# Retention and gated-MLP decoder: the sample's outer products leave TensorE

## The edit

Four things are done at once.

1. The sample's outer product leaves TensorE. ScalarE writes v of a head (16 x 512, bf16) to a scratch tensor in HBM, SyncE's queue reads one row of it back into all 128 partitions (`load_v`, ring of three), ScalarE decays the state in place, and VectorE adds k (a column for each partition, `kTs`, from two more transposes of the sample's k, which for the first head come ahead of its first update) times v in two halves. `sample_key` and `outer` are gone.
2. The scores of all but the last block's four chunks go to bank Z.
3. The tiles R, `lgb`, `lbb` and `gvs` change places, so that R0 and R1 are loaded one chunk step before the last block, and R2 and R3 after it; the first two slabs of layer 2 and its small weights are loaded later.
4. The last head's sample output is finished two chunks later between the layers, and two flushes of transposes come later in the MLP.

```diff
+    vscr = nc.dram_tensor("vscr", [H, NS, 512], BF16).ap()
...
-        R = [at(f"R{i}", p0 + 4096 * i, [128, D], F32) for i in range(4)]
+        R = [at(f"R{i}", p0 + 4096 * ((i + 2) % 4), [128, D], F32) for i in range(4)]
...
-        vsb = [at(f"vsb{i}", b0 + 9792 + 1024 * i, [128, 512], BF16) for i in range(2)]
-        kmb = [at(f"kmb{i}", b0 + 11840 + 512 * i, [128, 256], BF16) for i in range(2)]
+        vbc = [at(f"vbc{i}", b0 + 9792 + 1024 * i, [128, 512], BF16) for i in range(3)]
+        vsb = at("vsb", b0 + 20608, [NS, 512], BF16)
+        kTs = [at(f"kTs{i}", b0 + 21632 + 128 * i, [128, 2, NS], F32) for i in range(2)]
...
-        lgb = at("lgb", p0, [NS, D], F32)
-        lbb = at("lbb", p0 + 4096, [NS, D], F32)
-        gvs = at("gvs", p0 + 8192, [NS, 2048], F32)
+        lgb = at("lgb", p0 + 8192, [NS, D], F32)
+        lbb = at("lbb", p0 + 12288, [NS, D], F32)
+        gvs = at("gvs", p0, [NS, 2048], F32)
...
-                pt, free = take(('sc', g), X)
+                pt, free = take(('sc', g), X if g >= NG - NCH else Z)
...
-            def outer(w):
-                h = w // NS
-                (p0, free0), (p1, free1) = take(('su', w), X), take(('su', w), Y)
-                need((km_pool, w + 1))
-                need((sp_act, 3 * h + 2))
-                held(pe.matmul(p0, kmb[w % 2][:, 0:128], vsb[h % 2][:], start=True, stop=True), free0)
-                held(pe.matmul(p1, kmb[w % 2][:, 128:256], vsb[h % 2][:], start=True, stop=True), free1).then_inc(su_full, 1)
...
-                            proj(n, order(n)[2 * c], {5: (km_pool, g + 1), 6: (qs_pool, n_qs(g))})
+                            proj(n, order(n)[2 * c], {6: (qs_pool, n_qs(g))})
...
-                        outer(g)
...
-                        sample_T(('q', n // 4), qkb[n // 4 % 2], 2, (qkb_dve, n // 4 + 1))
+                        sample_T(('q', n // 4), qkb[n // 4 % 2], 4, (qkb_dve, n // 4 + 1))
...
-                if tc == 7:
+                if tc == 9:
                     sample_T(('g', 3), gts, 4, (sgt_pool, 4))
-                if tc == 8:
+                if tc == 10:
                     need((strn_dve, strn_no[('g', 3)] + 1))
                     sample_out(0, gTs, 12, RING + (PO,))
-                if tc == 11:
+                if tc == 13:
                     sample_T(('x', 0), xsb, 8, (sxb_act, 1))
                 if tc == 10:
...
-                        if hf == 0 and s == 0 and j in (1, 3):
-                            flush(14 + j // 2)
+                        if hf == 0 and s == 0 and j in (3, 5):
+                            flush(14 + j // 4)
...
+            def sample_decay(w):
+                s = stu[w % 4][:]
+                act.activation(s, s, AF.Copy, scale=g1[w // NS])._wait_ge(st_ld[w % 4], 16 * (w // 4 + 1)).then_inc(dec_act, 1)
...
+                        if h > 0:
+                            act.wait_ge(vs_st, 16 * h)
+                        act.activation(vsb[:], src, AF.Copy).then_inc(sp_act, 1)
...
+                act.wait_ge(sp_act, 3 * h + 2)
+                act.dma_start(out=vscr[h], in_=vsb[:]).then_inc(vs_st, 16)
...
+                    if 0 <= g + 1 < NG:
+                        sample_decay(g + 1)
...
-                dve.tensor_tensor(scb[g % 2][:], bank[X][:, 0:128], mask[:, g // 16, :], ALU.mult)._wait_ge(sc_full, g + 1).then_inc(sc_dve, 1)
+                dve.tensor_tensor(scb[g % 2][:], bank[home[('sc', g)]][:, 0:128], mask[:, g // 16, :], ALU.mult)._wait_ge(sc_full, g + 1).then_inc(sc_dve, 1)
...
-                s = stu[w % 4][:].rearrange("p a b -> p (a b)")
-                dve.wait_ge(su_full, w + 1)
-                dve.scalar_tensor_tensor(s, s, g1[w // NS], pair, ALU.mult, ALU.add)._wait_ge(st_ld[w % 4], 16 * (w // 4 + 1)).then_inc(ss_dve, 1)
+                h, u = divmod(w, NS)
+                if u == 0:
+                    dve.wait_ge(kTs_dve, h + 1)
+                dve.wait_ge(vb_ld[w % 3], 16 * (w // 3 + 1))
+                dve.wait_ge(dec_act, w + 1)
+                for dt in range(2):
+                    s = stu[w % 4][:, dt, :]
+                    ins = dve.scalar_tensor_tensor(s, vbc[w % 3][:], kTs[h % 2][:, dt, u:u + 1], s, ALU.mult, ALU.add)
+                ins.then_inc(ss_dve, 1)
...
-                dve.tensor_copy(qTs[:], v3(bankb[Z][:, 0:2 * NS], 2))._wait_ge(strn_full, no + 1).then_inc(strn_dve, 1)
+                dve.tensor_scalar(kTs[h % 2][:], v3(bankb[Z][:, 2 * NS:4 * NS], 2), 1.0 / 16.0, None, ALU.mult)._wait_ge(strn_full, no + 1).then_inc(kTs_dve, 1)
+                dve.tensor_copy(qTs[:], v3(bankb[Z][:, 0:2 * NS], 2)).then_inc(strn_dve, 1)
...
+                    if n == 1 and c == 0:
+                        sample_q(0)
                     if g >= 0:
                         sample_state(g)
...
-                    if n == 1 and c == 0 or n % 4 == 0 and 0 < n < NU and c == 3:
+                    if n % 4 == 0 and 0 < n < NU and c == 3:
                         sample_q(n // 4)
...
-            def sample_key(w):
-                if w == 0:
-                    pool.wait_ge(sc_ld, 48)
-                h, u = divmod(w, NS)
-                if w >= 2:
-                    pool.wait_ge(su_full, w - 1)
-                pool.tensor_scalar(kmb[w % 2][0:NS, :], qkb[h % 2][:, 256:512], dk16[:, u:u + 1], 1.0, ALU.mult, ALU.mult)._wait_ge(qkb_dve, h + 1).then_inc(km_pool, 1)
...
-                        sample_key(g + 1)
...
-                    if c == 1 and n % 4 == 0 and n > 0:
+                    if c == 1 and n % 4 == 0 and 0 < n < NU:
...
-            load_slab(17)
...
+                if tc in (6, 8):
+                    load_slab(13 + tc // 2)
             for hf in range(2):
                 s0 = 16 + 16 * hf
-                for i in range(2, 9):
+                for i in range(2, 8):
                     load_slab(s0 + i)
...
+                load_slab(s0 + 8)
...
+            def load_v(w):
+                if w >= NG:
+                    return
+                h, u = divmod(w, NS)
+                if w >= 3:
+                    sp.wait_ge(ss_dve, w - 2)
+                sp.wait_ge(vs_st, 16 * (h + 1))
+                sp.dma_start(out=vbc[w % 3][:], in_=vscr[h, u].partition_broadcast(128)).then_inc(vb_ld[w % 3], 16)
...
+                        load_R(0)
+                        load_R(1)
                         load_ln(0)
+                    if n == NU and c == 0:
+                        sp.wait_ge(po_full, 4 * (NU - 1))
                         load_R(2)
                         load_R(3)
-                    if n == NU and c == 0:
-                        sp.wait_ge(po_full, 4 * (NU - 1))
-                        load_R(0)
-                        load_R(1)
+                    if g == 0:
+                        load_v(0)
+                        load_v(1)
                     load_state(g + 3)
+                    load_v(g + 2)
                     if g > 1:
...
+                if tc == 6:
                     sp.wait_ge(po_full, NG)
                     sp.dma_start(out=wsTf[:], in_=v3(di['wsT'], 8)).then_inc(set_ld, 16)
...
```

More of the change, by code:

```diff
@@ L55, in _consts @@
     c['dmask'] = dm.reshape(128, NS * NS)
-    c['dk16'] = (np.eye(NS, dtype=f32) / 16.0)
     gl = [float(np.exp(f32(128.0) * lg[h])) for h in range(H)]
@@ L64 @@
     'cosT': [128, T], 'sinT': [128, T], 'cs_s': [NS, 128], 'sn_s': [NS, 128], 'causal': [128, 128],
-    'dmask': [128, NS * NS], 'dk16': [NS, NS],
+    'dmask': [128, NS * NS],
 }
@@ L148, in build_program @@
         csn = at("csn", b0, [NS, 256], F32)
-        dk16 = at("dk16", b0 + 1024, [NS, 16], F32)
         dmk = at("dmk", b0 + 1088, [128, NS, NS], BF16)
@@ L214, in build_program @@
         xs_ld = sem("xs_ld")
+        vs_st = sem("vs_st")
+        vb_ld = [sem(f"vb_ld{i}") for i in range(3)]
         st_ld = [sem(f"st_ld{i}") for i in range(4)]
@@ L227, in build_program @@
         sp_full = sem("sp_full")
-        su_full = sem("su_full")
         spos_full = sem("spos_full")
@@ L251, in build_program @@
         s1_act = sem("s1_act")
+        dec_act = sem("dec_act")
         son_act = sem("son_act")
@@ L264, in build_program @@
         qTm_dve = sem("qTm_dve")
+        kTs_dve = sem("kTs_dve")
         strn_dve = sem("strn_dve")
@@ L293, in build_program @@
         yt_pool = sem("yt_pool")
-        km_pool = sem("km_pool")
-        zero_pool = sem("zero_pool")
         srstd_pool = sem("srstd_pool")
@@ L375, in bank_read @@
                 return sp_act, 3 * a[0] + 3 if a[0] < H else 2 * a[0] + H + 2
-            done = {'sg': sg_act, 'sc': sc_dve, 'kT': kd_act, 'pu': s_dve, 'su': ss_dve, 'po': on_act,
+            done = {'sg': sg_act, 'sc': sc_dve, 'kT': kd_act, 'pu': s_dve, 'po': on_act,
                     'spos': sop_dve, 'sy': sy_dve, 'fl': fl_act, 'set': set_dve}[k]
@@ L822, in scalar_program @@
                     sample_normal(3)
-                if tc == 10:
+                if tc == 12:
```

(12 more changed lines are left out.)

## The program it belongs to

```python
def _retention_block(q, k, v, s0, lg):
    ...
    scores = jnp.einsum('bihd,bjhd->bhij', q, k) * decay[None]
    o = jnp.einsum('bhij,bjhe->bihe', scores, v)
    o = o + jnp.einsum('bihd,bhde->bihe', q, s0) * cross[None, :, :, None]
    k_dec = k * ...
    s1 = jnp.exp(L * lg)[None, :, None, None] * s0 + jnp.einsum('bjhd,bjhe->bhde', k_dec, v)
    return o, s1
# sample: L = 1, so s1 = exp(lg) * s0 + outer(k, v); o = q @ s1
# then: group norm, SiLU gate, w_out, x <- LayerNorm(ALPHA * x + mixer(x))
# layer 2: u, v, g = split(x @ w_in); y = gelu(u) * (ws @ LN(gelu(v)) + b) * silu(g); y @ w_out
```

## Baseline

| what | value |
|---|---|
| time, median of 3 runs | 1207.88 us (1203.39 to 1210.01) |
| the profiled execution's own time | 1203.98 us |
| its span, slowest core | 1202.4 us |
| busy: TensorE matmuls, VectorE, ScalarE, GpSimd | 90%, 63%, 37%, 44% |
| moved by DMA | 187.97 MB, 156 GB/s |

### Profiler output for the unedited kernel

The page is one execution under the profiler, slowest core; times in us unless marked ns, Lnnn a source line. Parts: engine busy times, 40 slices in busy tenths (PEclk is TensorE's granted clock), DMA queues, the critical chain, the costliest instruction groups (busy, mean ns, idle before and its releaser), DMA issues.

```text
span 1202.4 us, 16516 instructions; the slowest of 8 cores (1188.7 to 1202.4 us)
## 1 busy us (share of the span) xinstructions
PE 1080.9 (90%) x5501; PEld 491.3 (41%) x5610; DVE 754.6 (63%) x1150; ACT 446.2 (37%) x651; POOL 529.2 (44%) x707
## 2 busy tenths in 40 slices
PE   4599998999899989859868989999999997999996
PEld 1244443444344434324323444444444443444442
DVE  1166666666666666837558756655567638655587
ACT  0255565655556556424212243333300322433200
POOL 4066666665666566625222212433332106543332
PEclk9889999999999999999989999999999998999998
DMA  9969897579766886998877779444453843343322
GB/s 155 200 181 232 209 252 195 180 192 236 205 195 184 214 205 201 174 242 166 189 192 164 187 145 182 94 71 71 71 124 139 153 79 71 76 75 62 79 103 110
DMA packets 103061, 187.97 MB, mean 156 GB/s; under 512 B 40112, under 2 KB 48592, under 8 KB 96560
## 3 DMA queue, kind: packets, MB, share of 16 engines
q1 hardware_dynamic: 77072, 98.69, 30.0%
q0 software_dynamic: 8496, 54.66, 28.5%
q10 hardware_dynamic: 17408, 33.56, 7.7%
HBM read 172.14 MB, written 61.01 MB: 194 GB/s over the span
## 4 chain that ended last, share of the span: by engine, by line
PE 71%; DVE 10%; DMA 8%; issue 5%; POOL 4%; SPq 1%; ACT 1%; DVEq 0%; ACTq 0%; POOLq 0%
PE ps L685 17%; PE ps L551 10%; PE ps L641 9%; PE ps L434 9%; PE ps L432 7%; PE ps L445 7%; DMA sb_stu<-st 3%; DMA sb_R<-x 2%; PE ps L484 2%; DMA sb_slab<-w 2%; DVE sb_ropet L913 2%; PE ps L473 2%; DVE sb_R L988 1%; DVE sb_lstt L989 1%; POOL sb_lmvt L1171 1%
## 5 line engine op out<-in xcount | busy, mean ns | idle before, releaser
L685 PE MATMUL ps<-sb_XT,sb_slab 128*128 128x512 bf16 x998 | 231.1, 381 | 14.4 <-ACT sb_gvs L844 9.3
L685 PEld LDWEIGHTS ps<-sb_XT,sb_slab 128*128 128x128 bf16 x1024 | 98.1, 98 | 122.6 <-ACT sb_gvs L844 9.8
L1327 POOL TENSOR_TENSOR sb_YT<-sb_gelu,sb_mixt 128x512 bf16<-128x512 f32 x64 | 81.2, 1270 | 139.4 <-DVE sb_mixt L1132 131.9
L432 PE MATMUL ps<-sb_XT,sb_slab 128*128 128x512 bf16 x498 | 123.3, 389 | 16.1 <-DMA sb_slab<-w 12.0
L434 PE MATMUL ps<-sb_slab,sb_XT 128*128 128x512 bf16 x498 | 125.1, 393 | 4.4 <-DMA sb_slab<-w 3.3
L926 DVE SCALAR_TENSOR_TENSOR sb_stu<-sb_stu,ps 128x1024 f32<-128x1024 f32 x64 | 78.0, 1219 | 75.3 <-PE ps L516 56.1
L445 PE MATMUL ps<-sb_slab,sb_XT 128*128 128x512 bf16 x495 | 122.0, 387 | 0.8
L551 PE MATMUL ps<-sb_slab,sb_gTi 128*128 128x512 bf16 x498 | 116.3, 387 | 5.1 <-DMA sb_gTi<-gscr 2.9
L741 ACT ACTIVATE sb_s1b<-sb_stu 128x1024 bf16<-128x1024 f32 x64 | 67.6, 1057 | 134.1 <-DVE sb_stu L926 132.8
L551 PE MATMUL ps<-sb_slab,sb_YT 128*128 128x512 bf16 x502 | 110.7, 379 | 4.7 <-DVE sb_tanh L1143 2.4
L641 PE MATMUL ps<-sb_slab,sb_XT 128*128 128x512 bf16 x500 | 112.1, 382 | 1.7 <-DVE sb_R L988 1.1
(11 more groups left out here) (153 smaller groups left out, 1735.3 us busy)
## 6 DMA issues: line engine op xcount, KB each, us to landing
sb_slab<-w POOLq DMA_DIRECT2D x47, 1024.0 KB, 13.3
sb_stu<-st SPq DMA_DIRECT2D x64, 512.0 KB, 6.5
ss<-sb_stu ACTq DMA_DIRECT2D x64, 512.0 KB, 5.5
gscr<-sb_gt SPq DMA_DIRECT2D x64, 128.0 KB, 6.4
sb_R<-x SPq DMA_DIRECT2D x16, 512.0 KB, 5.4
x1scr<-sb_R SPq DMA_DIRECT2D x16, 512.0 KB, 4.1
sb_R<-x1scr SPq DMA_DIRECT2D x16, 512.0 KB, 4.1
y<-sb_R SPq DMA_DIRECT2D x16, 512.0 KB, 2.7
```

What stands on the lines that cost most here:

```text
L432: ins = pe.matmul(pt, col[s % 6][:, i, k, :], XT[:, b, k, :], start=(k == 0), stop=(k == 7))
L685: ins = pe.matmul(pt, col[sl % 6][:, t, k, :], XT[:, 2 * hf + bl, k, :], start=(k == 0), stop=(k == 7))
L1327: pool.tensor_tensor(YT[:, 4 * u[1] + u[2], 512 * u[3]:512 * u[3] + 512], gelu[q % 3][:], mixt[q % 2][:], ALU.mult).then_inc(yt_pool, 1)
```

## On the chip

Run time went up by 1.9%.

| | before | after |
|---|---|---|
| time, median | 1205.64 us | 1230.17 us |
| runs of the changed kernel that count | | 1227.09, 1228.42, 1231.92 us |
| ratio after / before | | 1.0192, 95% interval 1.014 to 1.0245 |
| the profiled execution's own time | 1203.98 us | 1227.09 us |
| its spans over the 8 cores | 1188.7 to 1202.4 us | 1202.2 to 1225.5 us |

The change makes the kernel 1.9% slower.

A forecast was written before the change was run, and what follows sets the result against it. The prediction took TensorE to bound 80 to 500 us. It summed -35 us (stage), +5 (v spread), +2 (start) and -18 (between layers) to -46 us, giving 1162 us, range 1140 to 1192.

The forecast's parts named there:

- Two matmuls of 0.21 us leave each unit, 27 us in 64 units.: Retention stage: taking the two outer-product matmuls off TensorE's chain saves 0.42 us a unit, 27 us over 64 units.
- The unit of 7.4 us: From 80 to 500 us, one prompt chunk with one sample state takes about 7.4 us, with TensorE issuing almost without gap.
- The scores in a bank of their own give 8 us.: Retention stage: the update's 11.3 us of waits behind the scores' mask go, counted as 8 since the next wait moves up.
- VectorE's 1.22 us becomes two halves of about 0.7.: Sample state update in each unit: VectorE's one instruction of 1.22 us becomes two of about 0.7 us, with room to spare.
- The other engines have room: ScalarE 5.4 us in a unit of 6.8.: Retention stage: ScalarE gains a decay priced like the 1.06 us cast, reaching about 5.4 us in a unit of 6.8.
- The v loads cost 5 us in the stage.: Retention stage: spreading v adds 128 KB a unit, DMA engines go to about 90% busy, and 5 us are lost.
- the way to lose: Slower, chance 0.08: v loads hold VectorE 1 us in each of 64 units, 20 us at start and between layers; 1239 us.
- The start costs 2 us.: Kernel start: v's store and load in series hold VectorE longer, but TensorE runs on until its projection banks fill; +2 us.
- Between the layers 18 us are given back.: Between the layers: earlier loads of R and a later last head save 18 of 15.9 us load and 11.5 us transposes.

## Review

### Why the prediction was wrong

The prediction was 1162 us (1140 to 1192), faster with a chance of 0.86; the kernel took 1230.17 us, against 1205.64 before. The main cause: taking the sample's outer products off TensorE did free it, but put VectorE's slower update and ScalarE's new decay into a serial round that ends in `kd`, the decayed key that TensorE's next state update needs. In about every second unit (one chunk step with one sample state) this round is longer than TensorE's work, and the loads of v stand right behind as the next bound. With everything of the change but that move, units 4 to 56 (52 of the 64, mean of the cores) took 384.4 us and the kernel 1172.0 us; with it, 431.7 and 1228.4. Of these 47.3 us, 14.5 went with the v loads (417.2 us without them), and 32.8 are the round's.

What the move brought was also taken away on the chip piece by piece, in kernels of which some leave out the right v rows and so only tell the time. From the changed kernel's 431.7 us, letting the sample update read a PSUM bank in the place of v gave 18.5 us; putting the decay behind `kd` gave 20.1 on the four cores that can be compared; both gave 32.8, and both with the v loads left out 70.6, down to 361.1 us, so that only TensorE's relief was left. The granted clock of TensorE (as a share of its full 2.4 GHz) went the same way, 0.95 to 0.97 over 100 to 440 us in the changed kernel and 1.00 in this last one, so each gain holds some clock as well; but the round shows at a clock of 1.00 too, where on core 7 a plain pair of units takes 15.55 us in the changed kernel, 14.26 with the outer products left on TensorE, and 13.39 in the last one.

Point by point:

- "Two matmuls of 0.21 us leave each unit, 27 us in 64 units." The size was right. Between the kernel with the outer products on TensorE (384.4 us) and the one with neither the long round nor the v loads (361.1 us) lie 23.3 us in 52 units, 0.45 us a unit against 0.42 worked out, and a plain pair of units takes 13.39 us for 14.26, 0.43 a unit. The changed kernel did not get to use them, as TensorE waited 65.4 us for `kd`. The unit of 7.4 us was put a little short: 397.4 us are 7.64 a unit in the kernel before.
- "The scores in a bank of their own give 8 us." Right in kind, too low: the kernel with the outer products left on TensorE ran units 4 to 56 in 384.4 and not 397.4 us, 13.0 less. Part of that is the granted clock, 1.00 where it was 0.98 or 0.99.
- "VectorE's 1.22 us becomes two halves of about 0.7." This is the first step that failed. The half does take 0.74 us, but only with nothing in its way. The old update read one input from SBUF and one from PSUM and took 1201 to 1223 ns whatever GpSimd did; the new one reads both v and the state from SBUF, and of its 128 halves on the slowest core the shortest took 733 ns, the median one 1161 and the longest 1761. The engines hold each other up in turn, as the changed kernel's timeline shows (core 7; start, duration; first GpSimd, then VectorE):

```profile
299.54 1.71 POOL L1202 TENSOR_TENSOR sb_kT<-sb_ropet,sb_ropet 128x512 bf16<-128x512 f32 x1
301.21 1.12 POOL L1211 TENSOR_TENSOR sb_qs<-sb_qT,sb_cross 128x256 bf16<-128x256 bf16 x1
```

```profile
298.46 3.33 DVE L929 SCALAR_TENSOR_TENSOR sb_stu<-sb_vbc,sb_kTs,sb_stu 128x512 f32<-128x512 bf16 x2
301.72 0.68 DVE L878 BATCH_NORM_STATS2 sb_stt<-ps 128x6 f32<-128x512 f32 x1
```

  Two halves took 3.33 us there, and GpSimd's second rope product 1.71 us where the first, of the same size, takes 1.27. Over the eight cores every half with no GpSimd instruction beside it, 196 of 1024, took 732 to 753 ns. With v read from a PSUM bank instead, the halves took 744 ns and GpSimd's product with q (`qs`) 675 ns in the place of 1103. The Trainium skill, in "SBUF — State Buffer" under "Who interferes with whom", says that a VectorE instruction with two SBUF inputs contends with a GpSimd instruction that reads SBUF, and that one with at most one SBUF input does not, outside the modes in which VectorE uses two ports. Both traces agree, with up to 1761 ns beside GpSimd on the slowest core on the one side and 734 to 752 on the other.
- "The other engines have room: ScalarE 5.4 us in a unit of 6.8." The load was about right and the conclusion wrong. ScalarE was busy 253 us of 400 in the stage (core 4, 8.26 us a unit, so about 5.2 us), and over the whole span it was 41% and VectorE 66%, yet TensorE waited for ScalarE, 27 times and 52.8 us between 100 and 500 us on the slowest core, since each engine takes its work in order and the work of one unit hands on from engine to engine: state update 1.22 us, sample update 2.3 in the mean and 3.4 in the units with waits, cast 1.06, decay 1.04, `kd` 0.47, and TensorE's next update. This round the prediction did not add up. The decay was priced well (1044 ns against 1057) and placed badly: it does not depend on the cast, but stands behind it and ahead of `kd`. Moving it alone took the time from 1228.4 to 1216.3 us.
- "The v loads cost 5 us in the stage." Too low. They cost 14.5 us in units 4 to 56 in the changed kernel (417.2 us without them), VectorE's waits for v being 15.0 us in the run, and 19 us in the whole time (1209.2 us without them). With the round shortened by both edits these waits grew to 52.2 us, and leaving the loads out gave 37.8 us more. The prediction had named them as the way to lose, at 1 us in each of 64 units and 20 us at the start and between the layers, and put the time at 1239 us for it. That this lies near the 1230.17 measured is in the main luck: the loads took 14.5 us of 52 units and not 52, and the larger part, the round, was not in it.
- "The start costs 2 us." It cost 6.1. In the first unit `kd` stood behind the first state's decay, which waited for its load: one wait of 19.3 us. With the decay behind `kd` the first state update starts at 42.8 and not at 60.1 us, but VectorE then waits 17.1 us for v (core 4), and unit 4 comes only 1.9 us earlier (cores 4 to 7).
- "Between the layers 18 us are given back." It was 9.8 us up to the MLP, so the term was too high. On the slowest core VectorE still waited 23.4 us for loads of R (the tiles of the residual), against 29.6 on the slowest core before. The wait for the sample's gated transposes, 9.2 to 12.2 us on the eight cores, did go, but one for ScalarE's copy of the activations out of the same bank grew from 1.5 to 4.6 us to 13.9 to 21.5. The changed kernel, waits of TensorE on core 7, 500 to 760 us:

```profile
PE ps L412 <- ACT sb_XT L782: 21.5, 3, 13.1
```

  The same wait stood, with 19.2 us, in the kernel that left the outer products on TensorE, so it is not the move's. The loads of R still rule there: they make 35.2% of the chain of waits from 600 to 680 us on that core. Another 17.0% is SyncE's issue of the transposing loads of the gated outputs, which stand ahead of them in its queue and hold it for 4 to 5 us each:

```profile
616.10 4.96 SPq L1374
621.16 0.51 SPq L1366
622.30 4.75 DMA sb_R<-x
```

  What the sum had not in it is the MLP, 13.7 us less. Before, GpSimd stood at the issue of a weight slab's load in the second half, waiting for TensorE to be done with the slab's place (53.6 us for that and the next), while VectorE wanted a variance from it, and TensorE stood for 9.3 us behind that. The kernel before, 920 to 1000 us:

```profile
POOL sb_slab L1187 <- PE ps L494: 53.6, 2, 28.5
...
DVE sb_GV L1091 <- POOL sb_vmvt L1173: 12.4, 1, 12.4
...
PE ps L685 <- ACT sb_gvs L844: 9.3, 1, 9.3
```

  These two waits, of 12.4 and 9.3 us, stand on all eight cores. In the changed kernel that load is issued behind the variances, the wait of 12.4 us is on none of them, and 1.4 us are left of the other. That this one line makes the whole 10.8 us was not tried by itself.

Left open: why some v loads take so long. Their median from issue to landing is 5.8 to 7.7 us on the eight cores, the longest 15.1 to 25.4 us, and VectorE's two waits for v on core 2 (6.8 us at 108 and 1.6 at 182 us) follow loads of weight slabs issued at 91 to 111 and at 152 to 167 us. The slabs are in line with it throughout: from 90 to 520 us on the eight cores, the v loads in flight together with a slab's load took 9.7 us in the median, 81 of 165 over 10 us, and the others 5.3 us, 2 of 257 over 10. No run moved the slabs, so this stays a coincidence in time, and what the order of SyncE's queue or the 1 KB packets do was not separated.

### What to carry to other kernels

Before work moves from the bound engine to ones with low busy shares, add up the round that one unit makes through all the engines' program orders, with what stands ahead of each step in its engine's order; here that round, not any share, set every second unit. An instruction that does not depend on the step before it, as the decay here, belongs behind what the bound engine waits for. An update of VectorE that turns a PSUM input into an SBUF one has to be priced with GpSimd at work beside it (here up to 1.76 us a half), and not by its shortest time alone (0.73).

### What the runs showed of the hardware

- The same `scalar_tensor_tensor` of 128 x 512 took 733 to 1761 ns on the slowest core with v and the state in SBUF, all over 753 beside a GpSimd instruction, and 734 to 752 ns with one of them in PSUM; GpSimd's product of 128 x 256 took 1103 and 675 ns on the same two kernels.
- A load that spreads 1 KB over 128 partitions landed after 5.8 to 7.7 us in the median of a core and after 25.4 us at the longest, in the same run: 9.7 us in the median beside a 1 MB slab's load, 5.3 without one. VectorE's waits for it grew from 15.0 to 52.2 us when the rest of the pipeline became quicker.
- Issuing a transposing load held SyncE's queue for 4.1 us in the median (2.9 to 11.9), a plain load of R for 0.46, on the same core of the changed kernel.
- Leaving the v loads out took 14.5 us off units 4 to 56 with the loop in place and 37.8 us without it: what a bound costs depends on the one ahead of it.
